# Picking the rows of two experts at once, with the scatter laid between the two turns of a mixture-of-experts kernel

## The chip, the cores and the metric

The kernel runs on one core of one Trainium2 chip. The metric is the device time of one execution in microseconds. The span of the profile runs from the first to the last instruction on the core and is a little shorter.

## What is computed

One layer of a bidirectional encoder on 256 tokens of width 1024, all in float32: a Fourier mixer and a windowed attention side by side, their projection, and then a mixture of experts. The last part is where nearly all of the time goes: 32 experts with 4 MB x 2 of gate-and-up weights and 4 MB of down weights each, of which every token uses 4.

```python
h2 = rmsnorm(x, norm2[l]).reshape(b * s, d)
logits = h @ w_router + b_router
top_vals, top_idx = lax.top_k(logits, 4)          # of 32 experts
gates = jax.nn.softmax(top_vals, axis=-1)
...
xb = h_pad[tok]                                    # the rows of one expert
gu = xb @ w_gate_up[e] + b_gate_up[e]              # 1024 -> 2048
g = jnp.minimum(gu[:, ::2], SWIGLU_LIMIT)
up = jnp.clip(gu[:, 1::2], -SWIGLU_LIMIT, SWIGLU_LIMIT)
act = g * jax.nn.sigmoid(g * SWIGLU_ALPHA) * (up + 1.0)
return act @ w_down[e] + b_down[e]                 # 1024 -> 1024
...
x = x + moe_ffn(...)                               # gated sum over the experts of a token
```

## The kernel before

Everything up to the router (the first 120 us) is untouched by the change, except for the layout of a few tiles. Then the kernel walks over the experts in pairs: `g` counts pairs, `p` is 0 or 1 and `i = 2 * g + p` is the expert. One expert takes at most 64 tokens (`SLOTS`) at a time, and with this input one walk over the 32 experts is enough. The first pair and the last pair are written out, the 14 between are a loop.

TensorE does these steps for an expert, in this order:

- `gate_up`: 32 matmuls of the 64 picked rows (`xe`, stationary) with 512 columns of weights each, into `bank[0]` and `bank[1]`. One 1 MB unit of weights (`gu`, a ring of 16) serves four of them. Two matmuls use one half of the array's columns each.
- `scatter_rows` of the expert before: 4 matmuls that add its output `y_sb`, by the matrix `scatter`, onto the sums in banks 4 to 7.
- `turn`: 4 transposes for each of two halves of the gate-and-up result, which ScalarE has copied into `gu_sb`. They go to `bank[2]` and `bank[1]`.
- `pick` of the next expert: 16 matmuls, `h2` stationary (128x128), the one-hot matrix `hot` moving (64 columns), into `bank[0]`. ScalarE copies it to `xe`.
- `gates_by_slot`: two transposes of `hot_gate`, from which ScalarE makes `scatter`.
- `down`: 16 matmuls, with one 1 MB unit of down weights (`dn`, a ring of 4) for four of them, into `bank[3]`. Units 0 and 1 need the first half of the activations, units 2 and 3 the second.

A float32 matmul shows as two records in the trace, a transpose as one.

VectorE makes the activations out of the turned halves: `inputs` for a half adds the bias (`guf`), limits (`gate_c`, `up_c`) and multiplies (`prod`); ScalarE's tanh gives `half_sig`; `outputs` for a half makes `ae`, the stationary operand of `down`. It runs `inputs` for both halves and then `outputs` for both. GpSimd makes `hot` and `hot_gate` from a table, `picks`, with one copy and two comparisons each.

SyncE issues every transfer on one queue. A unit of `gu` for expert i+2 is asked for when the `gate_up` of expert i has used its slot, a unit of `dn` for expert i+1 when the `down` of expert i has used its slot. For each expert the `gu` units stand first and the `dn` units behind them; in the last two pairs that ask for any, it is the other way round:

```python
with sp.Fori(0, pairs_less_3) as g:
    for p in range(2):
        next_gu(g, p)
        next_dn(g, p)
with sp.Fori(pairs_less_3, pairs_less_1) as g:
    for p in range(2):
        next_dn(g, p)
        next_gu(g, p)
next_dn(pairs_less_1, 0)
```

So the very last weights to come are the four `dn` units of expert 31.

Of the kernel before, what the change touches and what calls it, by code (L numbers as in the profile page):

```python
# [113 lines left out]
def hybrid_layer(nc, x, norm1, w_in, q_norm, k_norm, sinks, rel_bias, w_fourier, g_fourier_out, g_attn_out,  # L114
# [37 lines left out]
    xe = sb("xe", [KD, SLOTS], F32, 177.5)  # L152
# [11 lines left out]
    hot = sb("hot", [NT, SLOTS], F32, 198.5)  # L164
# [9 lines left out]
    trips = sb("trips", [4], I32, 206.8125)  # L174
    pick_now = sb("pick_now", [2, 2 * NT], F32, 206.84375)
    rel_sb = sb("rel_sb", [HQ], F32, 206.875)
# [26 lines left out]
    first_slots = cells(NT)  # L203
# [131 lines left out]
    def _(pool):  # L335
# [21 lines left out]
        def pick(which, j, steps):  # L357

            nc.gpsimd.tensor_copy(pick_now[:, which, :], picks[:, bass.ds(j, 1), :].rearrange("p a n -> p (a n)")).then_inc(pool_step, 1)  # L359

            pool.wait_ge(pool_step, steps)
            pool.sem_inc(pool_turn, 1)

        def tokens(j, steps):

            pick(0, j, steps)
            for t in range(NT):
                last = nc.gpsimd.tensor_scalar(hot[:, t, :], iota[:, 0:SLOTS], pick_now[:, 0, t:t + 1], None, ALU.is_equal)  # L368
            last.then_inc(hot_ready, 1)

        def gates(j, steps):

            pick(1, j, steps)
            for t in range(NT):
                last = nc.gpsimd.tensor_scalar(hot_gate[:, t, :], iota, pick_now[:, 1, t:t + 1], pick_now[:, 1, NT + t:NT + t + 1],  # L375
                                               ALU.is_equal, ALU.mult)
# [5 lines left out]
        pool.wait_ge(rows_ps, 1)  # L382
        tokens(1, 3)
        pool.wait_ge(s["trips_ready"], 1)
        last_trip = load_count(pool, 2)
        with pool.Fori(0, last_trip) as i:

            pool.wait_ge(rows_ps, i + 2)
            tokens(i + 2, i * 2 + 4)

            pool.wait_ge(scat_ps, i + 1)
            gates(i + 1, i * 2 + 5)
# [3 lines left out]
    def _(a):  # L396
# [109 lines left out]
        def iteration(g, p, more=True):  # L506
# [13 lines left out]
            if more:  # L520
                rows(i + 1)
# [23 lines left out]
    def _(v):  # L545
# [163 lines left out]
        step(nc.vector.tensor_scalar(first_slots, key[:, :, 0], -1.0, None, ALU.add))  # L709
        for t in range(NT):  # L710
            ins = nc.vector.tensor_scalar(hot[:, t, :], c("iota")[:, 0:SLOTS], first_slots[:, t:t + 1], None, ALU.is_equal)  # L711
# [44 lines left out]
        def iteration(g, p):  # L756
# [24 lines left out]
    def _(pe):  # L781
# [222 lines left out]
        pick(0)  # L1004

        def gate_up(g, p, first=False):

            i = 2 * g + p
            pe.wait_ge(rows_copied, i + 1)
            if not isinstance(i, int) or i > 0:  # L1010
                pe.wait_ge(turned_read, 2 * i)
            for k in range(GU_UNITS):
                slot = GU_UNITS * p + k
                pe.wait_ge(gu_in[slot], 16 * g + 16)
                for n in range(4):
                    ins = mm(bank[n // 2][SLOTS * (n % 2):SLOTS * (n % 2 + 1), :], xe[:, k, :], gu[slot][:, n * HALF:(n + 1) * HALF],  # L1016
# [7 lines left out]
        def scatter_rows(i):  # L1024
# [3 lines left out]
            for t in range(NT):  # L1028
# [3 lines left out]
            ins.then_inc(scattered, 1)  # L1032

        def turn(i):

            for a in range(2):
                pe.wait_ge(gu_copied, 2 * i + (a + 1))
                by_part = gu_sb[:, a, :].rearrange("q (p r j) -> q j r p", r=2, j=2)
                for j in range(2):
                    for r in range(2):  # L1040
# [72 lines left out]
```

## Time and profile before

| | us |
|---|---|
| median of three runs | 1073.72 |
| lowest and highest of them | 1072.8, 1074.0 |
| profiled execution, its device time | 1072.18 |
| its span | 1070.3 |
| TensorE busy | 1018.1 (95%) |
| VectorE, ScalarE, GpSimd busy | 163.4, 147.3, 96.2 |

The transfers move 418.62 MB, 391 GB/s over the span. Busy time of TensorE is that of pipelined matmuls whose ends are modelled, so that it is no measure of how much it has left. A record of the waits or of the chain that ended last says more.

### The profile page before, as it was taken

The page shows a single profiled execution, that of the slowest core. Times are in us where ns is not written, and L with a number is a line of the kernel's source. Part 1 is how long each engine was busy: PE and PEld are TensorE (multiplying, and loading weights), DVE is VectorE, ACT ScalarE, POOL GpSimd, SP SyncE. Part 2 cuts the span into 40 slices and gives each one's busy share as a digit, 9 for nine tenths or more (in the row PEclk, how much of TensorE's full clock was granted, in tenths as well). Part 3 has the DMA queues.
Part 4 walks back from the last instruction along what each step waited for, and adds up shares of the span by engine and source line. Part 5 has one row for each costly group of instructions (what it writes and reads, how often), then busy time and mean ns, then how long its engine had stood idle before and what let it go on. Part 6 is the DMA issues. An engine that isn't in the chain of part 4 may idle for free.

```text
span 1070.3 us, 14131 instructions
## 1 busy us (share of the span) xinstructions
PE 1018.1 (95%) x5157; PEld 465.3 (43%) x5157; DVE 163.4 (15%) x440; ACT 147.3 (14%) x318; POOL 96.2 (9%) x206
## 2 busy tenths in 40 slices
PE   7999899999999999999999999999999999999996
PEld 4756544444444444444444433444444443344442
DVE  1341311111111111111111101111111110111111
ACT  1162111111111110111111001011111101011111
POOL 0100100000111111111110011111111001111110
PEclk9999799999999999999999999999999999999998
DMA  7983479999999999999999999999999999999992
GB/s 293 363 326 157 197 296 400 421 421 421 422 422 423 422 422 422 422 422 422 422 422 421 423 423 421 421 422 423 422 422 422 423 422 422 421 421 422 422 422 116
DMA packets 62008, 418.62 MB, mean 391 GB/s; under 512 B 7912, under 2 KB 9600, under 8 KB 12712
## 3 DMA queue, kind: packets, MB, share of 16 engines
q1 hardware_dynamic: 61992, 418.39, 94.6%
q8 instruction: 11, 0.18, 0.1%
q14 instruction: 5, 0.04, 0.0%
HBM read 417.30 MB, written 1.06 MB: 391 GB/s over the span
## 4 chain that ended last, share of the span: by engine, by line
PE 46%; DMA 25%; SPq 25%; issue 2%; DVE 1%; ACT 0%; DVEq 0%; POOL 0%
DMA dn<-in_w_down_dram 25%; PE bank L1016 17%; SPq L236 16%; PE bank L1054 11%; SPq L239 9%; PE bank L998 5%; PE bank L910 3%; PE bank L1030 2%; PE bank L825 1%; PE bank L1042 1%; PE bank L842 1%; PE bank L826 1%; PE bank L896 1%; PE bank L882 1%; PE bank L990 0%
## 5 line engine op out<-in xcount | busy, mean ns | idle before, releaser
L1016 PE MATMUL bank<-gu,xe 128*64 128x512 f32 x2048 | 446.6, 594 | 0.7 <-ACT xe L398 0.7
L1016 PEld LDWEIGHTS bank<-gu,xe 128*64 128x64 f32 x2048 | 147.5, 137 | 293.8 <-issue 292.9
L1054 PE MATMUL bank<-dn,ae 128*64 128x512 f32 x1024 | 240.4, 603 | 31.6 <-DMA dn<-in_w_down_dram 29.1
L740 DVE TENSOR_TENSOR guf<-bank,b_gu 128x512 f32<-128x512 f32 x64 | 44.0, 688 | 803.7 <-PE bank L1042 803.5
L1054 PEld LDWEIGHTS bank<-dn,ae 128*64 128x64 f32 x1024 | 67.7, 137 | 181.6 <-issue 128.2
L998 PE MATMUL bank<-hot,h 128*128 128x64 f32 x1024 | 121.3, 278 | 0.3 <-DVE hot L711 0.3
L998 PEld LDWEIGHTS bank<-hot,h 128*128 128x128 f32 x1024 | 120.5, 197 | 0.7 <-DVE hot L711 0.7
L398 ACT ACTIVATE gu_sb<-bank 128x512 f32<-128x512 f32 x64 | 38.3, 598 | 412.2 <-PE bank L1016 412.2
L359 POOL COPY pick_now<-picks 128x4 f32 (+1 forms) x64 | 12.2, 190 | 812.6 <-PE bank L998 806.7
L1030 PE MATMUL bank<-y_sb,scatter 64*128 64x512 f32 x256 | 63.6, 615 | 0.7 <-ACT y_sb L398 0.7
L398 ACT ACTIVATE y_sb<-bank 128x512 f32<-128x512 f32 x32 | 19.1, 598 | 248.0 <-PE bank L1054 248.0
L375 POOL TENSOR_SCALAR hot_gate<-const,pick_now 128x128 f32<-128x128 f32 x64 | 50.3, 791 | 6.9 <-POOL pick_now L359 6.9
L519 ACT ACTIVATE half_sig<-gate_c 128x256 f32<-128x256 f32 x64 | 26.7, 418 | 138.6 <-DVE gate_c L742 138.6
L1042 PEld LDWEIGHTS bank<-const,gu_sb 128*128 128x128 f32 x256 | 33.3, 210 | 24.5 <-issue 23.5
L1030 PEld LDWEIGHTS bank<-y_sb,scatter 64*128 64x128 f32 x256 | 22.0, 186 | 41.8 <-issue 40.2
L1042 PE MATMUL bank<-const,gu_sb 128*128 128x128 f32 x256 | 39.6, 297 | 0.0
L910 PE MATMUL bank<-w_out_sb,mix_t 128*128 128x512 f32 x64 | 28.4, 596 | 0.0
L368 POOL TENSOR_SCALAR hot<-const,pick_now 128x64 f32<-128x64 f32 x64 | 27.4, 440 | 6.7 <-POOL pick_now L359 6.7
L746 DVE SCALAR_TENSOR_TENSOR prod<-up_c,gate_c 128x256 f32<-128x256 f32 x64 | 27.2, 425 | 2.5
L753 DVE SCALAR_TENSOR_TENSOR ae<-half_sig,prod 128x256 f32<-128x256 f32 x64 | 24.1, 419 | 0.0
L398 ACT ACTIVATE xe<-bank 128x512 f32<-128x512 f32 x32 | 19.1, 598 | 35.3 <-PE bank L998 35.3
L742 DVE TENSOR_SCALAR gate_c<-guf 128x256 f32<-128x256 f32 x64 | 18.8, 294 | 2.2
(137 smaller groups left out, 319.2 us busy)
## 6 DMA issues: line engine op xcount, KB each, us to landing
gu<-in_w_gate_up_dram SPq DMA_DIRECT2D x256, 1024.0 KB, 26.2
dn<-in_w_down_dram SPq DMA_DIRECT2D x128, 1024.0 KB, 25.9
w_in_sb<-in_w_in_dram SPq DMA_DIRECT2D x8, 640.0 KB, 10.3
w_out_sb<-in_w_out_dram SPq DMA_DIRECT2D x1, 4096.0 KB, 16.1
toep<-bias_rows_dram SPq DMA_DIRECT2D x1, 1536.0 KB, 8.0
const<-in_consts_dram SPq DMA_DIRECT2D x1, 1152.0 KB, 10.2
x_sb<-in_x_dram SPq DMA_DIRECT2D x2, 512.0 KB, 3.9
out_dram<-out_sb SPq DMA_DIRECT2D x4, 256.0 KB, 2.5
```

What stands on the lines that cost most here:

```text
L236: sp.dma_start(gu[slot][:, :], w_gu_v[bass.ds(e, 1), k].rearrange("a p n -> (a p) n")).then_inc(gu_in[slot], 16)
L239: sp.dma_start(dn[u][:, :], w_dn_v[bass.ds(e, 1), u].rearrange("a p n -> (a p) n")).then_inc(dn_in[u], 16)
L368: last = nc.gpsimd.tensor_scalar(hot[:, t, :], iota[:, 0:SLOTS], pick_now[:, 0, t:t + 1], None, ALU.is_equal)
L375: last = nc.gpsimd.tensor_scalar(hot_gate[:, t, :], iota, pick_now[:, 1, t:t + 1], pick_now[:, 1, NT + t:NT + t + 1], ALU.is_equal, ALU.mult)
L398: return nc.scalar.activation(dst, src, ACT.Copy, **k)
L740: nc.vector.tensor_tensor(guf[:, :].rearrange("p (j c s) -> p j c s", j=2, c=4), T, bias, ALU.add).then_inc(turned_read, 1)
L910: ins = mm(bank[4 + 2 * t + h][:, :], mix_t[:, t, k, :], w_out_sb[:, k, h * 512:(h + 1) * 512], start=start and k == ks[0], stop=stop and ...
L998: ins = mm(bank[0][:, k * SLOTS:(k + 1) * SLOTS], h2[:, t, k * P:(k + 1) * P], hot[:, t, :], start=t == 0, stop=t == NT - 1)
L1016: ins = mm(bank[n // 2][SLOTS * (n % 2):SLOTS * (n % 2 + 1), :], xe[:, k, :], gu[slot][:, n * HALF:(n + 1) * HALF], start=k == 0, stop=k = ...
L1030: ins = mm(acc(t, h)[:, :], scatter[SLOTS * h:SLOTS * (h + 1), t * P:(t + 1) * P], y_sb[SLOTS * h:SLOTS * (h + 1), :], start=False, stop=F ...
L1042: ins = tr(bank[2 - a][:, at:at + P], by_part[:, j, r], ident)
L1054: ins = mm(bank[3][SLOTS * n:SLOTS * (n + 1), :], ae[:, u // 2, r, u % 2, :], dn[u][:, r * D + n * HALF:r * D + (n + 1) * HALF], start=u = ...
```

## The change

Three things. The rows of both experts of a pair are picked in one go: `hot` has 128 columns, the matmuls of `pick` have 128 moving columns, and they are done once in a pair, behind the turns of its second expert (and once ahead of the loop). The result takes two banks (3 and 0), each copied by ScalarE as soon as its half is there, and `xe` holds both experts. TensorE's `scatter_rows` is cut by token tile, one part behind each turn, so that the first turn comes right behind `gate_up`. VectorE does `outputs` of a half right behind its `inputs`. The program of SyncE, which issues the transfers, is the same.

```diff
@@ vector
             for a in range(2):
                 inputs(i % E, a, 2 * i + a)
-            if not isinstance(i, int) or i > 0:
-                v.wait_ge(dn_used, 2 * DN_UNITS * g + DN_UNITS * p)
-            for a in range(2):
+                if a == 0 and (not isinstance(i, int) or i > 0):
+                    v.wait_ge(dn_used, 2 * DN_UNITS * g + DN_UNITS * p)
                 outputs(a, 2 * i + a)
@@ vector, ahead of the experts
-        for t in range(NT):
-            ins = nc.vector.tensor_scalar(hot[:, t, :], c("iota")[:, 0:SLOTS], first_slots[:, t:t + 1], None, ALU.is_equal)
+        for t in range(NT):
+            for n in range(2):
+                ins = nc.vector.tensor_scalar(hot[:, t, n * SLOTS:(n + 1) * SLOTS], c("iota")[:, 0:SLOTS], first_slots[:, t, n:n + 1], None, ALU.is_equal)
@@ tensor
-        def pick(j):
-
-            for k in range(KD):
-                for t in range(NT):
-                    ins = mm(bank[0][:, k * SLOTS:(k + 1) * SLOTS], h2[:, t, k * P:(k + 1) * P], hot[:, t, :],
-                             start=t == 0, stop=t == NT - 1)
-            ins.then_inc(rows_ps, 1)
+        def pick():
+
+            for b in range(2):
+                for k in range(4):
+                    for t in range(NT):
+                        ins = mm(bank[3 - 3 * b][:, k * SLOTS2:(k + 1) * SLOTS2], h2[:, t, (4 * b + k) * P:(4 * b + k + 1) * P], hot[:, t, :],
+                                 start=t == 0, stop=t == NT - 1)
+                ins.then_inc(rows_ps, 1)
...
             gate_up(g, p, first)
-            if not first:
-                scatter_rows(i - 1)
-            turn(i)
-            if more:
-                pe.wait_ge(hot_ready, i + 1)
-                pick(i + 1)
+            for a in range(2):
+                turn(i, a)
+                if not first:
+                    scatter_rows(i - 1, range(a, a + 1))
+            if p == 1 and more:
+                pe.wait_ge(hot_ready, g + 1)
+                pick()
+                pe.wait_ge(rows_copied, 2 * g + 3)
             gates_by_slot(i)
             down(g, p)
@@ scalar
-        def rows(j):
-
-            a.wait_ge(rows_ps, j + 1)
-            copy(xe[:, :, :], bank[0][:, :].rearrange("p (k n) -> p k n", k=KD)).then_inc(rows_copied, 1)
+        def rows(g):
+
+            for b in range(2):
+                a.wait_ge(rows_ps, 2 * g + (b + 1))
+                copy(xe[:, 4 * b:4 * b + 4, :, :], bank[3 - 3 * b][:, :].rearrange("p (k e n) -> p k e n", k=4, e=2)).then_inc(rows_copied, 1)
...
-            if more:
-                rows(i + 1)
+            if p == 1 and more:
+                rows(g + 1)
```

How the instructions stand on TensorE in the loop, for the first expert of a pair, from behind its `gate_up` to its `down`. Before (L1030 is the scatter, L1042 a turn, L998 the pick, L1063 the gates, L1054 the down matmuls):

```order
L1030 MATMUL bank<-y_sb,scatter 128x512 [waits scat_sb,y_copied]
L1030 MATMUL bank<-y_sb,scatter 128x512 x3
L1037 REGISTER_ALU
L1042 MATMUL bank<-const,gu_sb 128x128 [waits gu_copied]
L1042 MATMUL bank<-const,gu_sb 128x128 x3
L1037 REGISTER_ALU
L1042 MATMUL bank<-const,gu_sb 128x128 [waits gu_copied]
L1042 MATMUL bank<-const,gu_sb 128x128 x3
L998 MATMUL bank<-hot,h_91 128x64 [waits hot_ready]
L998 MATMUL bank<-hot,h_91 128x64 x15
L1063 MATMUL bank<-const,hot_gate 128x128 [waits turned_read,gates_by_token]
```

And now (L1037 is the scatter, L1049 a turn, L1070 the gates):

```order
L1049 MATMUL bank<-const,gu_sb 128x128 [waits gu_copied]
L1049 MATMUL bank<-const,gu_sb 128x128 x3
L1037 MATMUL bank<-y_sb,scatter 128x512 [waits scat_sb,y_copied]
L1037 MATMUL bank<-y_sb,scatter 128x512
L1049 MATMUL bank<-const,gu_sb 128x128 [waits gu_copied]
L1049 MATMUL bank<-const,gu_sb 128x128 x3
L1037 MATMUL bank<-y_sb,scatter 128x512 [waits scat_sb,y_copied]
L1037 MATMUL bank<-y_sb,scatter 128x512
L1070 MATMUL bank<-const,hot_gate 128x128 [waits turned_read,gates_by_token]
```

The scatter has moved from ahead of the first turn to behind each turn, and the pick is gone from this expert.

The second expert of a pair, at the same place of TensorE's program, now ends with the pick of the next pair (L1004), with 128 columns, and has a wait for ScalarE's copy behind it:

```order
L1037 MATMUL bank<-y_sb,scatter 128x512 [waits scat_sb,y_copied]
L1037 MATMUL bank<-y_sb,scatter 128x512
L1004 MATMUL bank<-hot,h_91 128x128 [waits hot_ready]
L1004 MATMUL bank<-hot,h_91 128x128 x15
L1070 MATMUL bank<-const,hot_gate 128x128 [waits turned_read,gates_by_token,rows_copied]
```

VectorE, the last expert, from the product of its first half. Before (L740 to L746 are `inputs`, L753 is `outputs`):

```order
L746 SCALAR_TENSOR_TENSOR prod<-up_c,gate_c 128x256 [waits moe_step]
L737 REGISTER_ALU
L740 ISA [waits turned]
L740 TENSOR_TENSOR guf<-bank,b_gu 128x512
L742 TENSOR_SCALAR gate_c<-guf 128x256 [waits turned_read]
L743 TENSOR_SCALAR up_c<-guf 128x256
L745 ISA [waits gate_ready]
L746 SCALAR_TENSOR_TENSOR prod<-up_c,gate_c 128x256 [waits moe_step]
L762 REGISTER_ALU
L752 REGISTER_ALU [waits sig_ready,dn_used]
L753 SCALAR_TENSOR_TENSOR ae<-half_sig,prod 128x256 [waits moe_step]
```

And now (L746 to L752, and L759):

```order
L752 SCALAR_TENSOR_TENSOR prod<-up_c,gate_c 128x256 [waits moe_step]
L768 REGISTER_ALU
L758 REGISTER_ALU [waits sig_ready,dn_used]
L759 SCALAR_TENSOR_TENSOR ae<-half_sig,prod 128x256 [waits moe_step]
L743 REGISTER_ALU
L746 ISA [waits turned]
L746 TENSOR_TENSOR guf<-bank,b_gu 128x512
L748 TENSOR_SCALAR gate_c<-guf 128x256 [waits turned_read]
L749 TENSOR_SCALAR up_c<-guf 128x256
```

The first half's `ae` stood behind all the work on the second half and now stands ahead of it; it waits there for ScalarE's tanh of its own half.

## Rows read from the trace of the kernel before

**Rows 1.** Stretches of time: each engine's busy us, clock, DMA share, GB/s.

```profile
core 0: us, PE busy (x) PEld busy (x) DVE busy (x) ACT busy (x) POOL busy (x), PEclk, DMA share, GB/s
134.00:160.00 26.00, 25.98 (x116) 11.14 (x118) 3.81 (x10) 2.90 (x6) 1.64 (x5) 1.00 0.75 296
500.00:600.00 100.00, 94.11 (x482) 39.08 (x480) 11.41 (x30) 11.11 (x22) 8.22 (x18) 1.00 1.01 422
1040.00:1070.00 30.00, 21.25 (x92) 7.36 (x88) 5.09 (x12) 3.99 (x8) 0.00 (x0) 0.89 0.38 153
```

**Rows 2.** The chain that ended last, expert 4: start us, us, what.

```profile
247.76 13.73 PE bank L1016 x64
261.49 1.92 PE bank L1030 x8
264.57 3.52 PE bank L998 x32
268.32 7.02 PE bank L1054 x32
```

**Rows 3.** Timeline of TensorE, experts 25 and 26: start, us, work [idle before].

```profile
863.35 13.90 PE L1016 MATMUL bank<-gu,xe 128*64 128x512 f32 x64
...
893.17 13.90 PE L1016 MATMUL bank<-gu,xe 128*64 128x512 f32 x64
...
921.23 1.94 PE L1054 MATMUL bank<-dn,ae 128*64 128x512 f32 x8 [0.46 <-DMA dn<-in_w_down_dram]
```

**Rows 4.** The chain again, experts 27 and 31 and the end.

```profile
923.17 13.73 PE bank L1016 x64
...
1033.45 13.73 PE bank L1016 x64
...
1053.72 8.62 PE bank L1054 x32
1063.02 2.01 PE bank L1030 x8
```

**Rows 5.** Stretches at the end, columns as in the first group.

```profile
1045.00:1050.00 5.00, 5.00 (x28) 2.10 (x24) 0.01 (x1) 1.20 (x2) 0.00 (x0) 1.00 0.69 285
1050.00:1055.00 5.00, 1.95 (x9) 0.82 (x9) 3.79 (x10) 1.11 (x3) 0.00 (x0) 0.84 0.00 0
1055.00:1060.00 5.00, 5.00 (x20) 1.48 (x18) 0.00 (x0) 0.00 (x0) 0.00 (x0) 0.82 0.01 3
```

**Rows 6.** Timeline, expert 31, from its last gate-up matmuls to its down.

```profile
1046.46 0.60 ACT L398 ACTIVATE gu_sb<-bank 128x512 f32<-128x512 f32 x1 [12.36 <-PE bank L1016]
...
1049.04 1.23 PE L1042 MATMUL bank<-const,gu_sb 128*128 128x128 f32 x8
1049.99 0.69 DVE L740 TENSOR_TENSOR guf<-bank,b_gu 128x512 f32<-128x512 f32 x1 [23.62 <-PE bank L1042]
...
1051.04 0.42 ACT L519 ACTIVATE half_sig<-gate_c 128x256 f32<-128x256 f32 x1 [3.21 <-DVE gate_c L742]
1051.24 0.43 DVE L746 SCALAR_TENSOR_TENSOR prod<-up_c,gate_c 128x256 f32<-128x256 f32 x1
...
1053.17 0.75 DVE L753 SCALAR_TENSOR_TENSOR ae<-half_sig,prod 128x256 f32<-128x256 f32 x2
```

**Rows 7.** The chain in the first stages: other float32 matmuls with 128x128 weights.

```profile
52.55 3.65 PE bank L853 x16
...
83.52 3.52 PE bank L882 x32
...
121.00 7.10 PE bank L998 x32
```

**Rows 8.** Timeline ahead of the first pick.

```profile
118.04 0.58 PE L973 MATMUL bank<-route,const 128*128 128x32 f32 x2 [3.33 <-DVE route L693]
...
120.53 0.42 DVE L711 TENSOR_SCALAR hot<-const,small 128x64 f32<-128x64 f32 x2
```

**Rows 9.** Two stretches of TensorE's clock, columns as in the first group.

```profile
118.00:120.00 2.00, 1.96 (x10) 1.96 (x11) 1.88 (x5) 0.00 (x0) 0.00 (x0) 0.53 1.01 426
...
132.00:134.00 2.00, 2.00 (x11) 0.59 (x8) 0.00 (x0) 0.00 (x0) 0.00 (x0) 1.00 0.07 12
```

More of the change, by code:

```diff
@@ L163, in hybrid_layer @@
     half_sig = sb("half_sig", [2, 4 * SLOTS], F32, 196.5)
-    hot = sb("hot", [NT, SLOTS], F32, 198.5)
+    hot = sb("hot", [NT, SLOTS2], F32, 206.1875)
     junk = sb("junk", [FW], F32, 199)
@@ L355, in _, with pick @@
         iota = c("iota")
-        def pick(which, j, steps):
-            nc.gpsimd.tensor_copy(pick_now[:, which, :], picks[:, bass.ds(j, 1), :].rearrange("p a n -> p (a n)")).then_inc(pool_step, 1)
+        def pick(to, j, n, steps):
+            nc.gpsimd.tensor_copy(pick_now[:, to:to + n, :].rearrange("p a n -> p (a n)"), picks[:, bass.ds(j, n), :].rearrange("p a n -> p (a n)")).then_inc(pool_step, 1)
             pool.wait_ge(pool_step, steps)
@@ L364, in tokens @@
         def tokens(j, steps):
-            pick(0, j, steps)
-            for t in range(NT):
-                last = nc.gpsimd.tensor_scalar(hot[:, t, :], iota[:, 0:SLOTS], pick_now[:, 0, t:t + 1], None, ALU.is_equal)
+            pick(0, j, 2, steps)
+            for n in range(2):
+                for t in range(NT):
+                    last = nc.gpsimd.tensor_scalar(hot[:, t, n * SLOTS:(n + 1) * SLOTS], iota[:, 0:SLOTS], pick_now[:, n, t:t + 1], None, ALU.is_equal)
             last.then_inc(hot_ready, 1)
         def gates(j, steps):
-            pick(1, j, steps)
+            pick(2, j, 1, steps)
             for t in range(NT):
-                last = nc.gpsimd.tensor_scalar(hot_gate[:, t, :], iota, pick_now[:, 1, t:t + 1], pick_now[:, 1, NT + t:NT + t + 1],
+                last = nc.gpsimd.tensor_scalar(hot_gate[:, t, :], iota, pick_now[:, 2, t:t + 1], pick_now[:, 2, NT + t:NT + t + 1],
                                                ALU.is_equal, ALU.mult)
@@ L381, in _ @@
         gates(0, 2)
-        pool.wait_ge(rows_ps, 1)
-        tokens(1, 3)
         pool.wait_ge(s["trips_ready"], 1)
[L385 to L392, printed above, removed]
+        last_pair = load_count(pool, 0)
+        with pool.Fori(0, last_pair) as g:
+            pool.wait_ge(rows_ps, 2 * g + 2)
+            pool.sem_inc(pool_turn, 1)
+            tokens(2 * g + 2, 3 * g + 3)
+            for n in range(1, 3):
+                pool.wait_ge(scat_ps, 2 * g + n)
+                pool.sem_inc(pool_turn, 1)
+                gates(2 * g + n, 3 * g + (3 + n))
+        pool.wait_ge(scat_ps, 2 * last_pair + 1)
+        pool.sem_inc(pool_turn, 1)
+        gates(2 * last_pair + 1, 3 * last_pair + 3)
     @block.scalar
@@ L1022, in gate_up, with scatter_rows @@
                     begin_sums()
-        def scatter_rows(i):
+        def scatter_rows(i, tiles=range(NT)):
             pe.wait_ge(y_copied, i + 1)
             pe.wait_ge(scat_sb, i + 1)
-            for t in range(NT):
+            for t in tiles:
                 for h in range(2):
@@ L1031, in scatter_rows, with turn @@
                              start=False, stop=False, skip_group_check=True)
[L1032 to L1040, printed above, removed]
-                        at = (2 * j + r) * P
-                        ins = tr(bank[2 - a][:, at:at + P], by_part[:, j, r], ident)
-                ins.then_inc(turned, 1)
+            if t == NT - 1:
+                ins.then_inc(scattered, 1)
+        def turn(i, a):
+            pe.wait_ge(gu_copied, 2 * i + (a + 1))
+            by_part = gu_sb[:, a, :].rearrange("q (p r j) -> q j r p", r=2, j=2)
+            for j in range(2):
+                for r in range(2):
+                    at = (2 * j + r) * P
+                    ins = tr(bank[2 - a][:, at:at + P], by_part[:, j, r], ident)
+            ins.then_inc(turned, 1)
         def down(g, p):
```

20 lines of the change are left out of this document (11 added, 9 removed).

## The prediction, made before the changed kernel was run

> **What bounds the kernel now.** I read the stretches of time first. In the middle of the run the DMA engines are busy all the time and move 422 GB/s [rows 1]: there the kernel takes what its weights take. One unit of weights, 1.049 MB, is 2.485 us, and an expert has twelve, 29.8 us. The timeline agrees: gate-up of expert 25 starts at 863.35 and that of expert 26 at 893.17 [rows 3], 29.82 us, and a `down` unit has a short wait for its transfer ahead of it (0.46 us in the row).
>
> The chain that ended last shows a second regime. In an early expert TensorE has no wait at all: gate-up 13.73, scatter 1.92, then 1.16 to the pick (the turns), 3.52 of pick and 0.23 of gates (3.75 from the start of the pick to that of `down`), and `down` 7.02 [rows 2]. The next gate-up starts at 268.32 + 7.02, 27.58 us after this one. That is less than 29.8, so TensorE slowly works off what had been loaded ahead, and from then on it waits about 2.2 us per expert. The third regime is the end: from 923.17 to 1033.45 there are four experts in 110.28 us [rows 4], 27.57 each, TensorE bound again. This is where SyncE changes its order, so that a `down` no longer has to wait behind the gate-up weights of the next expert, and one expert's worth of those, 19.9 us of transfers, is given up as reserve.
>
> So the question isn't what TensorE saves per expert, but which end is later: that of the transfers, or that of TensorE. The stretch 1045 to 1050 has the DMA engines busy for 0.69 of it, and nothing after it but the output [rows 5]: the last weights are there at 1048.4. TensorE starts the last `down` at 1053.72, ends it 8.62 later and the sums of the last scatter end at 1065.0 [rows 4]. Before, the transfers have 5 us to spare at the last `down`, and 13.9 us lie between the last byte and the end of that `down`. TensorE's work sets the end; the transfers stand not far behind.
>
> **What the change costs and saves, by stage.**
>
> *The pick.* Two picks of 64 columns become one of 128. The trace has no float32 matmul with 128x128 weights and 128 columns, but both neighbours [rows 7]: 64 columns take 3.52 / 32 = 110 ns a record (in another place, and so does the pick itself in rows 2), 256 columns 3.65 / 16 = 228 ns. Two cycles a column at 2.4 GHz would be 213 ns for 256 and 53 for 64, so that the 110 ns at 64 columns isn't the stream of columns but the weights, and 128 columns need 107 for their stream. I take 110 ns and 3.5 us for the pair; the upper bound is 228 ns and 7.3 us, as dear as the two picks before.
>
> *The order of turns and scatter.* The first turn now needs ScalarE's copy right after the gate-up. It starts at 1046.46 and takes 0.60 [rows 6], up to 1047.06, and gate-up ends at 1047.18: with a semaphore's way I take 0.1 us of wait. The scatter, cut in two, stays 1.92.
>
> *The activations.* For the first expert of a pair no pick covers them any more. From the start of the first turn to the first `guf` it is 0.95 us (1049.04 to 1049.99), then tanh ends at 1051.46 and the product at 1051.67, an `ae` takes about 0.4, and TensorE starts 0.17 after it (the first of the two ends near 1053.55, `down` starts at 1053.72) [rows 4, 6]: 0.95 + 1.68 + 0.4 + 0.2 = 3.2 us from the first turn. TensorE's own work meanwhile is 0.58 + 0.96 + 0.58 + 0.96 + 0.23 = 3.3 us. Just covered; if it is not, the price is the difference, some tenths. The second half has all of the first two `down` units (3.5 us) for 2.3 us of VectorE. ScalarE's copy of the picked rows, 0.6 us, comes behind the second tanh and while the second half of the pick runs.
>
> *An expert on TensorE:* first of a pair 27.58 - 3.52 + 0.1 = 24.2 us, second 27.7 us; 51.9 a pair, against 59.7 of transfers. So in the middle the saved 3.3 us a pair only lengthen the wait for weights: worth nothing, 7.8 us of waits a pair in place of 4.5.
>
> *The start.* VectorE makes four pieces of `hot` in place of two (0.42 us for two [rows 8]), which puts off the first pick by up to 0.4 us, and with it everything. The transfers are short of work from 134 to 160 [rows 1], as the gate-up of expert 0 sets their slots free; that isn't changed. The `down` of expert 0 comes some 1.5 us sooner, which closes part of what gap is left after 160. I set the two against each other: the end of the transfers stays at 1048.4, give or take 1.
>
> *The end.* TensorE leaves the middle where the last `down` unit of expert 26 landed, at 921.2 [rows 3], as before. Experts 27 to 30 are two firsts and two seconds: 103.7 us in place of 110.3, and gate-up of expert 31 starts at 1026.9. Its last weights have only the four `dn` units behind them: 1048.4 - 4 x 2.485 = 1038.5 at the earliest. The same reckoning puts the last unit of expert 26, with 52 units after it, at 919.2, and it was seen at 921.2; so up to 2.0 later. TensorE wants that unit at 1026.9 + 7/8 x 13.73 = 1038.9. With the middle of both, gate-up ends at 1041.4 and not at 1047.2: **5.8 us**. From there to the last `down` it was 6.53 (1047.19 to 1053.72) and will be 3.4: **3.1 us**. The last `down` took 8.62 where 7.02 is usual, since the clock was down to 0.84 and 0.82 of full [rows 5] behind the idle time ahead of it; with 3.4 us full of work this goes: **1.6 us**. It then runs from 1044.8 to 1051.8. Its last unit of weights has landed by 1048.5, so the transfers would allow 1050.2; they nearly bind, and cap any further gain. The 8.0 us behind it (copy, scatter, output) stay.
>
> Sum: 10.5 us off the span, 1059.8. The profiled execution had 1072.18 with a span of 1070.3, and so 1061.7; the median of the runs was 1.5 above it: **1063.2 us**.
>
> **A rule against it.** At the start TensorE stood idle for 3.33 us [rows 8], and then ran at 0.53 of full, the lower level, and was back at full by 132 [rows 9]: up to 13 us at 1.2 GHz. The change makes such gaps: in the middle, TensorE reaches the `down` of a pair's first expert 1.8 + 13.7 + 3.4 = 18.9 us after the landing of the last unit before it, and the next one lands 29.8 - 7.5 = 22.4 us after it: 3.5 us idle, once a pair. The Trainium skill (TensorE: Matmul & The Clock Gate, HAM oscillation — how this bites in real kernels) tells of just such a kernel, whose waits for weights were long enough to drop the clock at every one of them. By that rule the saved work would be paid back in slow matmuls at every pair; by my sum it is not paid for, since the slow ones fall into time that would be waited away.
>
> **The rivals.**
> - *The slow clock outlasts the wait.* x us at half clock cost x/2. A pair has 7.8 us to spare, so the transfers stay ahead up to x = 15.6 us. At 13 us, as at the start, a pair has 58.4 us of work, and only the end may feel it, where the gap ahead of expert 26's `down` still slows the gate-up of 27: up to 4 us of the gain lost, 1067. **Chance 0.08.**
> - *Slower than before.* The same at x = 20 us: 61.9 us a pair, 2.2 us more than the transfers, some ten pairs between 300 and 920, 22 us lost against 10.5 won: 1085. It decides from x = 17.7 (1.05 us a pair), and nothing in the trace shows the low level for so long under gate-up matmuls. **0.05.**
> - *The pick is as dear as two.* At 228 ns a record the second of a pair takes 31.5 us, and four experts at the end 111.4, 1.1 longer than before; what comes behind gate-up still gives 3.1 + 1.6. Gain 3.6, 1070.1. The 64-column rows speak against it. **0.09.**
> - *Nothing happens*, because the transfers bound the end anyway or end later by what TensorE gives. The 5 us between the last byte and the last `down` speak against. 1073.7. **0.08.**
> - *As forecast*, 1060.5 to 1066: **0.70.**
>
> **How the numbers follow.** Faster by over 0.2% (2.1 us, about what can be told from no change) are the forecast, the first and the third rival, 0.87; the same 0.08; slower 0.05. The range goes from 1060.5, where the transfers cap the gain, to 1070.5, which takes in the dear pick; outside it are the slow case, no change, and a little below.
>
> **What would show it.** In the changed profile: records of the pick at 110 to 120 ns with 128 columns; pairs of 59.7 us in the middle at 422 GB/s; a wait near 3.5 us ahead of every second `down`, and whether the clock drops there; the last weights in at about 1048; gate-up of expert 31 starting near 1027 with a wait of a microsecond or so on its last units; 3.4 us from its end to the last `down`, which takes 7.0; 8.0 behind it. I am wrong if the transfers end later than 1050, if the first `down` of a pair waits for `ae`, or if a pair in the middle takes over 60 us.

## The result: 1060.4 us, 3 us below the forecast and just outside its range

| | before | changed |
|---|---|---|
| median, us | 1073.86 | 1060.39 |
| lowest and highest of four | 1072.8, 1076.71 | 1058.4, 1061.61 |
| profiled execution, device time and span | 1072.18, 1070.3 | 1058.4, 1056.3 |
| ratio | | 0.9874, 95% interval 0.9849 to 0.9898 |

The kernel got faster, as forecast; 10.5 us were forecast and 13.5 came. The chain of the changed kernel that ended last, from where TensorE leaves the middle (L1023 is gate-up, L1004 the pick, L1061 the `down`, L1037 the scatter, L1049 the turns; compare with [rows 2, 4]):

```profile
915.92 1.94 PE bank L1061 x8
917.86 13.73 PE bank L1023 x64
935.07 3.77 PE bank L1004 x32
939.05 7.02 PE bank L1061 x32
946.07 13.73 PE bank L1023 x64
963.65 7.02 PE bank L1061 x32
970.67 13.73 PE bank L1023 x64
...
1008.91 26.60 DMA gu<-in_w_gate_up_dram
1035.55 1.94 PE bank L1023 x8
1041.34 7.04 PE bank L1061 x32
1049.05 2.01 PE bank L1037 x8
```

Expert 27, with a pick, takes 28.2 us and expert 28, without, 24.6. The last gate-up waits for its last unit of weights, and its end, 1037.49, is set by the transfers, as the middle is. Behind it stand 3.85 us to the `down`, 7.04 for it and 7.92 to the end. The stretches at the end (columns as in [rows 1]; compare with [rows 5]):

```profile
1040.00:1045.00 5.00, 5.00 (x24) 1.69 (x26) 2.43 (x7) 0.69 (x2) 0.00 (x0) 1.00 0.75 310
1045.00:1050.00 5.00, 4.30 (x20) 1.36 (x18) 0.00 (x0) 0.60 (x1) 0.00 (x0) 1.00 0.00 0
```

The last byte is in at 1043.75 (the transfers are busy for 0.75 of the stretch from 1040, and for nothing of the next) and not at 1048.4. That is the part that the forecast did not have, and it comes from the start. Timeline of TensorE there, and two stretches (compare with [rows 7 to 9]):

```profile
121.11 5.19 PE L1004 MATMUL bank<-hot,h 128*128 128x128 f32 x32 [0.51 <-DVE hot L717]
126.99 3.65 PE L1023 MATMUL bank<-gu,xe 128*64 128x512 f32 x16 [0.69 <-ACT xe L402]
...
139.00 10.52 PE L1023 MATMUL bank<-gu,xe 128*64 128x512 f32 x48
...
152.58 7.09 PE L1061 MATMUL bank<-dn,ae 128*64 128x512 f32 x32 [1.09 <-DVE ae L759]
```

```profile
118.00:120.00 2.00, 2.00 (x11) 2.00 (x12) 1.90 (x6) 0.00 (x0) 0.00 (x0) 0.50 1.01 426
124.00:126.00 2.00, 2.00 (x20) 2.00 (x19) 0.00 (x0) 0.60 (x1) 0.00 (x0) 1.00 0.61 250
```

The clock is low here too at 118, but full again by 124, in the middle of the first pick. That pick takes 5.19 us where the single one took 7.10; the first two units of gate-up, now at full clock, take 3.65, and the remaining six start at 139.00 where they stood at 142.3. The `down` of expert 0 comes 5 us sooner, 3.3 of them by the start and the rest since no pick stands ahead of it. The stretch from 160 to 168, where the transfers had short pauses before, shows what that does, first before and then changed:

```profile
160.00:168.00 8.00, 8.00 (x40) 2.73 (x38) 0.00 (x0) 0.60 (x1) 1.10 (x2) 1.00 0.94 345
```

```profile
160.00:168.00 8.00, 8.00 (x40) 2.65 (x38) 0.00 (x0) 0.31 (x1) 0.00 (x0) 1.00 1.02 424
```

Last, the middle, first expert of a pair, at its `down`:

```profile
848.83 1.94 PE L1061 MATMUL bank<-dn,ae 128*64 128x512 f32 x8 [2.83 <-DMA dn<-in_w_down_dram]
```

That is the wait that was forecast at 3.5 us. From 371 on there are ten such waits, of 2.83 to 2.87 us, and the clock fell behind every second of them. Two stretches, behind the waits that end at 431.29 and at 490.97:

```profile
432.00:436.00 4.00, 4.00 (x16) 1.13 (x12) 0.00 (x0) 0.00 (x0) 0.00 (x0) 0.68 1.01 420
492.00:496.00 4.00, 2.84 (x14) 0.51 (x10) 0.00 (x0) 0.00 (x0) 0.00 (x0) 1.00 1.01 420
```

The transfers move 420 GB/s in both: the slow matmuls stand ahead of weights that are not there yet. In e1, the same kernel once more, the clock fell behind seven of the ten, and the time was the same.

### The profile page after: what moved, and what is told of

Read it like the earlier page. It is cut to its first block, busy times and chain, and to the rows that moved or that the text cites. A ratio compares the mean times of both kernels' runs of the same rounds, so it can differ in the third digit from the quotient of the medians.

```text
span 1056.3 us, 13080 instructions
## 1 busy us (share of the span) xinstructions
PE 982.2 (93%) x4645; PEld 409.6 (39%) x4645; DVE 171.4 (16%) x442; ACT 146.9 (14%) x318; POOL 92.2 (9%) x185
## 3 DMA queue, kind: packets, MB, share of 16 engines
HBM read 417.30 MB, written 1.06 MB: 396 GB/s over the span
## 4 chain that ended last, share of the span: by engine, by line
PE 38%; SPq 29%; DMA 29%; issue 2%; DVE 1%; ACT 0%; DVEq 0%; POOL 0%
DMA dn<-in_w_down_dram 25%; SPq L236 19%; PE bank L1023 14%; PE bank L1061 10%; SPq L239 8%; PE bank L915 3%; DMA gu<-in_w_gate_up_dram 3%; PE bank L1004 2%; PE bank L1037 2%; PE bank L847 1%; PE bank L1049 1%; DMA w_in_sb<-in_w_in_dram 1%; PE bank L830 1%; PE bank L901 1%; PE bank L887 1%
## 5 line engine op out<-in xcount | busy, mean ns | idle before, releaser
L1023 PE MATMUL bank<-gu,xe 128*64 128x512 f32 x2048 | 445.4, 592 | 0.7 <-ACT xe L402 0.7
L1061 PE MATMUL bank<-dn,ae 128*64 128x512 f32 x1024 | 245.4, 618 | 53.4 <-DMA dn<-in_w_down_dram 52.3
L1023 PEld LDWEIGHTS bank<-gu,xe 128*64 128x64 f32 x2048 | 146.8, 137 | 293.2 <-issue 291.1
L746 DVE TENSOR_TENSOR guf<-bank,b_gu 128x512 f32<-128x512 f32 x64 | 44.0, 687 | 781.9 <-PE bank L1049 781.9
L1061 PEld LDWEIGHTS bank<-dn,ae 128*64 128x64 f32 x1024 | 69.1, 140 | 207.8 <-issue 126.9
L359 POOL COPY pick_now<-picks 128x4 f32 (+2 forms) x47 | 9.0, 191 | 809.6 <-PE bank L1070 800.4
L1037 PE MATMUL bank<-y_sb,scatter 64*128 64x512 f32 x256 | 72.0, 640 | 0.7 <-ACT y_sb L402 0.7
L1004 PEld LDWEIGHTS bank<-hot,h 128*128 128x128 f32 x512 | 59.7, 195 | 12.4 <-issue 11.4
L1004 PE MATMUL bank<-hot,h 128*128 128x128 f32 x512 | 62.8, 282 | 0.5 <-DVE hot L717 0.5
L402 ACT ACTIVATE y_sb<-bank 128x512 f32<-128x512 f32 x32 | 19.1, 597 | 272.4 <-PE bank L1061 272.4
L1049 PEld LDWEIGHTS bank<-const,gu_sb 128*128 128x128 f32 x256 | 35.7, 209 | 49.7 <-ACT gu_sb L402 26.2
L1049 PE MATMUL bank<-const,gu_sb 128*128 128x128 f32 x256 | 47.9, 309 | 0.0
L759 DVE SCALAR_TENSOR_TENSOR ae<-half_sig,prod 128x256 f32<-128x256 f32 x64 | 29.2, 456 | 2.6
L752 DVE SCALAR_TENSOR_TENSOR prod<-up_c,gate_c 128x256 f32<-128x256 f32 x64 | 27.2, 425 | 2.5
L369 POOL TENSOR_SCALAR hot<-const,pick_now 128x64 f32<-128x64 f32 x60 | 25.1, 439 | 3.1 <-POOL pick_now L359 3.1
L402 ACT ACTIVATE xe<-bank 128x512 f32<-128x512 f32 x32 | 19.1, 597 | 43.3 <-PE bank L1004 43.3
L1037 PEld LDWEIGHTS bank<-y_sb,scatter 64*128 64x128 f32 x256 | 19.4, 184 | 9.5 <-ACT y_sb L402 1.6
```

Of the source, the lines that this page charges most:

```text
L402: return nc.scalar.activation(dst, src, ACT.Copy, **k)
L746: nc.vector.tensor_tensor(guf[:, :].rearrange("p (j c s) -> p j c s", j=2, c=4), T, bias, ALU.add).then_inc(turned_read, 1)
L759: nc.vector.scalar_tensor_tensor(out=ae[:, a, :, :, :].rearrange("p j h s -> p (j h s)"), in0=half_sig[:, a, :], scalar=1.0, in1=prod[:, a ...
L1004: ins = mm(bank[3 - 3 * b][:, k * SLOTS2:(k + 1) * SLOTS2], h2[:, t, (4 * b + k) * P:(4 * b + k + 1) * P], hot[:, t, :], start=t == 0, sto ...
L1037: ins = mm(acc(t, h)[:, :], scatter[SLOTS * h:SLOTS * (h + 1), t * P:(t + 1) * P], y_sb[SLOTS * h:SLOTS * (h + 1), :], start=False, stop=F ...
L1049: ins = tr(bank[2 - a][:, at:at + P], by_part[:, j, r], ident)
```

## The experiments

The kernels of one group ran on the same chip: e1 to e4, e5 to e8, e9 to e12, e13 to e16. Each group had its own runs of the kernel before, with medians of 1074.2, 1073.9, 1072.9 and 1073.7, so that a difference between two groups is uncertain by a microsecond or more. In the traces, the start moves by 1 or 2 us from run to run, and in four of the 18 by 6 or 7 (e3, e7, e11 and e12; the last section shows it): their rows stand that much later, and the profiled executions of e3 and e12, 1081.63 and 1079.34 us, are long for their groups.

**e1, the changed kernel once more.** 

> The changed kernel once more, for its spread and for a second look at the start. In its first trace TensorE was back at full clock 124 us in, in the middle of the first pick, where the kernel before had to wait until 131; the first pick took 5.2 us in place of 7.1 and the last byte of weights was in 4.7 us sooner. Theory A, the 128 columns of the first pick bring the clock back sooner, and the start moves the whole stream of weights: clock at full by about 124 again, last gate-up ends near 1037.5 in the profile, 1060.4 us. Theory B, it was chance (where the idle time ahead of the pick happened to fall): in another profile the clock comes back near 131 and the end is 3 to 5 us later; the four times so far, 1058.4 to 1061.6, would then be two groups.

1060.14 us, ratio 0.9879 (0.9851 to 0.9907). Its first pick took 5.45 us, and the gate-up behind it ran at full clock. The other kernels with a first pick of 128 columns and nothing done to the idle time ahead of it have it at 5.2 to 6.2 us, and the two with 64 columns (before and e2) at 7.09: not chance. The last byte came 916.7 us behind the start of gate-up of expert 0, as in the first trace (1043.7 - 127.0). Nine of the changed kernel's ten times lie from 1058.4 to 1061.6, one group and not two; the last section comes back to the tenth, 1067.37.

**e12, the first pick in matmuls of 64 columns**, the test of what brings the clock back.

```diff
+                    for part in range(parts):       # 2 in the first pick, 1 in all others
+                        ... hot[:, t, part * n:(part + 1) * n]
```

> The changed kernel with its first pick, and this one alone, cut into matmuls of 64 columns (64 records in place of 32, same rows). Theory A, it is the wider stream of columns that brings the clock back during the first pick: the clock now stays at its lower level through all of it, 64 x 222 ns = 14.2 us, gate-up of expert 0 starts 9 us later than in the changed kernel and still at the low clock, and the end is 9 to 12 us later, 1069 to 1072. Rival B, the clock comes back a few us after the idle time whatever runs: some 15 records at 222 ns and the rest at 115, 8.9 us, and the end 3 to 4 us later, 1064.

1069.95 us, 9.8 above e1. Timeline of TensorE and the stretch over the pick:

```profile
128.37 13.92 PE L1006 MATMUL bank<-hot,h 128*128 128x64 f32 x64 [0.51 <-DVE hot L717]
142.97 6.25 PE L1026 MATMUL bank<-gu,xe 128*64 128x512 f32 x16 [0.69 <-ACT xe L402]
```

```profile
128.00:142.00 14.00, 13.63 (x64) 13.64 (x64) 2.96 (x28) 0.60 (x1) 1.87 (x3) 0.50 0.34 140
```

The lower level holds for all of the 14 us and into the gate-up, though TensorE is busy throughout. In e1 the same weights with 128 columns had the clock back within the pick. It isn't the late start of this trace: e3 and e7 have that too, and their first picks took 5.25 and 5.17 us. Theory A holds. Not all of the 9.8 us is the clock, though: at 110 ns a record the 64 records would have taken 7.0 us at full clock, an estimate, where the 32 wide ones take 3.8.

**e13, the kernel before with a wide first pick.**

```diff
+                    if isinstance(j, int) and j == 0 and k < KD - 1:
+                        ... hot[:, t, :].unsqueeze(1).broadcast_to([P, 2, SLOTS]) ...
```

> The kernel before, with nothing changed but the moving operand of its very first pick: 128 columns (the 64 twice over) in 14 of its 16 matmuls; what is computed stays the same. Theory A, the start accounts for its share by the clock alone: full clock comes back in the middle of that pick, it takes 5.2 to 5.9 us in place of 7.1, expert 0 is 3 us earlier, the stream of weights with it, and since TensorE leaves the middle with a landing, the end as well: 1070.5 to 1071.5 us. Rival B, in the kernel before the end is TensorE's and a sooner start is lost in the middle: 1073 to 1074.

1070.29 us, ratio 0.9968 (0.9956 to 0.9980), 3.4 us (2.1 to 4.7) better than before by matmuls that compute half of their columns for nothing.

```profile
121.92 5.96 PE L999 MATMUL bank<-hot,h 128*128 128x128 f32 x28 [0.20 <-DVE hot L711]
127.72 0.56 PE L1002 MATMUL bank<-hot,h 128*128 128x64 f32 x4
```

The pick took 6.4 us, longer than the 5.2 to 5.9 expected, and the first two units behind it 3.65 in place of 5.13. Counted from the second router matmuls (113.69, and 112.78 before), the six units that free slots start 2.2 us sooner, and the span ends 2.3 us sooner. So a sooner start is not lost in the middle, even where TensorE sets the last stage.

**e14, every pick in the pairs done twice.**

```diff
             if p == 1 and more:
                 pe.wait_ge(hot_ready, g + 1)
+                ... the 32 records of the pick once more, no signal ...
                 pick()
```

> The changed kernel with every pick in the pairs done twice (same rows, same results): 3.8 us more for each second expert, so that a pair costs TensorE what it did with single picks, while order, halves and start stay as changed. Theory A, what the pair pick saves in the loop matters only in the last four experts: experts 27 and 29 lose 3.8 us each, 7.6 in all, the reserve there is under a microsecond, so gate-up of expert 31 starts 5 to 7.6 us later and the end is 1065.5 to 1068. Rival B, the saved time is waited away at the end as well: 1060 to 1062. The idle time ahead of a second expert's down goes, so the clock should be a little higher.

1067.82 us, 7.7 above e1, at the clock 0.995. The chain at the end, L1086 being the extra pick:

```profile
992.77 3.77 PE bank L1086 x32
996.54 3.57 PE bank L1004 x32
...
1031.94 13.73 PE bank L1023 x64
...
1049.52 7.04 PE bank L1061 x32
```

The change does 16 picks where there were 32, and 15 more are here again. Only those of experts 27 and 29 are felt. Each takes 31.8 us and not 28.2, since the second of two picks in a row takes 3.57: 7.2 us added, 7.7 measured. In the middle a pair still takes 59.65 us.

**e2, the order and the halves alone**, with single picks.

```diff
-            if not first:
-                scatter_rows(i - 1)
-            turn(i)
+            for a in range(2):
+                turn(i, a)
+                if not first:
+                    scatter_rows(i - 1, range(a, a + 1))
```

> The kernel before with the order alone changed: scatter laid between the turns and the activations finished half by half, one pick of 64 columns per expert as before. Theory A: the first pick has 64 columns, so the clock comes back near 131 and the last byte is in near 1048 as before; an expert costs TensorE 0.4 us more than 27.6 (the cut scatter and the wait for the first copy, as seen in the changed kernel), 1.8 us in the last four, and behind the last gate-up 2.7 and 1.6 us are won: 1071.3 us. Theory B for the start: the clock may come back sooner here too, and then the end is still TensorE bound and moves by at most as much as the gate-up of expert 0 does. Rival C, the order is what gave the change its whole gain: 1061 us.

1070.80 us, ratio 0.9962 (0.9944 to 0.9979). As theory A has it: first pick 7.09 us, last `down` 3.9 us behind the gate-up.

**e3, the pair pick alone**, with the old order on TensorE and VectorE.

> The change without the new order: rows of two experts picked together, but the scatter ahead of both turns and the activations of both halves made before either is finished. Theory A: the start is as in the changed kernel (full clock near 124), the last gate-up is bound by its weights and ends near 1037.5 in the profile, then 6.5 us to the last down and 8.6 for it (clock low again) and 8.0 behind: 1062.6 to 1064.8 us, some 4 above the changed kernel. If the start is not earlier with 128 columns, it is 1066 or more. Rival C, the order gave it all: 1073.

1075.73 us, ratio 1.0014 (0.9998 to 1.0030): no gain, and no theory had it. Timeline of TensorE at the `down` of a first expert, and a stretch within it:

```profile
507.28 9.89 PE L1062 MATMUL bank<-dn,ae 128*64 128x512 f32 x32 [2.70 <-DVE ae L759]
```

```profile
510.00:515.00 5.00, 5.00 (x20) 1.55 (x18) 0.00 (x0) 0.00 (x0) 0.00 (x0) 0.70 1.02 423
```

With the pick gone nothing covers the activations, TensorE waits 2.70 us (and 0.57 shortly before, ahead of the gates), the clock falls, and the `down` takes 9.89 in place of 7.02. A pair takes 58.0 us (479.69 to 537.70), hardly under the 59.7 of its transfers. At the end, where TensorE should run ahead, experts 27 to 30 take 115.9 us (927.02 to 1042.88) against 110.3 before.

**e5, fillers in that wait:** six matmuls of no use ahead of the `down` of first experts and of the last.

```diff
             gates_by_slot(i)
+            if p == 0 or not more:
+                for n in range(6):
+                    mm(bank[3][:, :], ident, h2[:, 0, 0:HALF], start=True, stop=True)
             down(g, p)
```

> The pair pick with the old order (the kernel that took 1075.7 us), with six matmuls of no use (float32, 512 columns, results overwritten) ahead of the down where nothing covers the activations: first experts of a pair and the last expert. They fill the 2.7 us in which TensorE waits for ae and take nothing from its work. Theory A, that wait is harmful because the clock falls to its lower level behind it: the down of those experts takes 7.1 us in place of 9.8, a first expert 27.5 in place of 30.3, TensorE leaves the middle with the last down unit of expert 26 again and the end is 1064 to 1067 us. Rival B, the wait itself is the cost and the clock does not matter: still 1073 to 1078.

1076.74 us: no gain. But the trace has the clock at 0.995 and the `down` at 7.02, and the fillers at more than their hole:

```profile
1024.51 5.15 PE bank L1089 x12
1029.66 7.02 PE bank L1062 x32
```

They took 2.5 us more than the wait (5.15 - 2.70), and the full clock gave 2.8 (9.89 - 7.02). The time fell where rival B had it, but with fillers of this size both theories give it, so that the experiment decides nothing.

**e9, three fillers in place of six.** 

> The pair pick with the old order once more, with three matmuls of no use in place of six: the six took 5.2 us (0.43 a record, two records each), 2.5 more than the 2.7 us of wait that they were to fill, and so ate what the full clock gave. Three take 2.6 us. Theory A, the low clock behind the wait for ae is what costs (2.8 us in each such down): a first expert takes 27.5 us, a pair 55.1 in place of 58.0, TensorE waits for weights again in the middle, and the end is 1064 to 1067 us. Rival B, the wait alone is to blame: 1073 or more.

1068.73 us, ratio 0.9969 (0.9949 to 0.9989): 7.0 better than e3 by useless work alone, or 5.6 if each is taken against its own group's kernel before; 1.7 above what was expected. The chain at the end:

```profile
968.51 7.09 PE bank L1062 x32
975.59 13.73 PE bank L1024 x64
...
1048.57 2.58 PE bank L1089 x6
1051.15 7.04 PE bank L1062 x32
```

A first expert takes 27.6 us and not 30.3; in the traces experts 27 to 30 give 5.5 us and the last `down` 1.4. So a third to nearly a half of the 15.6 us between e3 and the changed kernel is the clock. The rest goes in the main with the wait itself, which e9 fills and doesn't remove: experts 27 to 30 take 110.4 us in e9 and 105.4 in the changed kernel, and from the last gate-up to its `down` it is 6.6 and 3.85.

**e4, the halves undone** in the changed kernel, the order on TensorE kept.

```diff
-                if a == 0 and (not isinstance(i, int) or i > 0):
-                    v.wait_ge(dn_used, ...)
-                outputs(a, 2 * i + a)
+            ... wait, then outputs of both halves
```

> The changed kernel with only the VectorE part undone: inputs of both halves, then outputs of both. The first ae comes about 4.7 us behind the start of the first turn and not 3.0, where no pick covers it (first experts of a pair, and the last expert): each first expert costs TensorE 0.9 us more. In the middle that is waited away anyway. At the end experts 28 and 30 lose it, most of it into the wait for the last gate-up weights, and expert 31 loses 0.9 in full; if the idle time there drops the clock again, 1 to 2 us on top. 1061.3 to 1063.5 us. Rival: no difference, 1060.4, if the weights of the last down bind.

1065.02 us, 4.9 above e1, where 1.2 to 3.4 was expected. The wait of 0.87 us ahead of each uncovered `down` is there, here that of expert 28 in the timeline of TensorE:

```profile
967.86 2.37 PE L1062 MATMUL bank<-dn,ae 128*64 128x512 f32 x10 [0.87 <-DVE ae L759]
```

The spans of the two traces are 5.9 us apart (1062.2 and 1056.3), and what these waits at the end add is 2.6 of it, as expected. The other 3.3 come from the start, where a stretch over the `down` of expert 0 (columns as in [rows 1]) reads:

```profile
156.00:162.00 6.00, 6.00 (x24) 1.94 (x22) 0.00 (x0) 0.00 (x0) 0.00 (x0) 0.78 1.04 340
```

In expert 0 the wait for `ae` is 2.70 us (1.09 in the changed kernel) and the clock falls behind it. The `down` that frees the slots for the next weights is late, the last byte is in at 1047.2 where it was 1043.75, and TensorE leaves the middle at 921.2 where it was 917.9. The size was missed in the same place as in the prediction: the start.

**e7 and e15, the biases of `down` added in expert 1** and not in expert 0.

```diff
                 if first and k == 1:
                     begin_sums()
+                if isinstance(i, int) and i == 1 and k == 1:
+                    add_biases()      # the four matmuls with b_down_sb, out of begin_sums
```

> The changed kernel with the four matmuls that add the biases of down (4.2 us on TensorE) moved from the gate-up of expert 0 into that of expert 1. The transfers stand idle for some 6 us in expert 0 (136.5 to 142.3) as no slot is free. Theory A, the end moves with the start of the stream: the gap shrinks by 4.2 us and the end comes 4 us sooner, 1056. Rival B, the time comes back as idle transfers in expert 1 or TensorE's own work at the end binds: 1058 to 1060.

> The late biases once more; its six runs lay between 1057.0 and 1065.4. In the profiled one the routing came 7 us late (119.98 against 112.56 for the second router) and the last byte 929.7 us behind it, against 931.2 in the changed kernel. Theory A, the moved biases give little by themselves: the transfers idle in expert 0 for less, but the gap comes back behind it: 1059 to 1060. Theory B, the 4 us are there and the late routing hid them: median near 1057.

1060.13 us (1057.01 to 1065.37), then 1056.72 (1056.02 to 1060.51, ratio 0.9843, 0.9831 to 0.9856). The second set has none of the late starts of the first. It is 3.4 us below e1, theory B of the second text, but the two sets differ by as much. And from the second router matmuls to the end of the span the two traces take 942.9 and 944.5 us, where the changed kernel's take 943.7 and 944.0. What the moved biases are worth by themselves is not settled.

**e6, e8, e10, e11 and e16, matmuls of no use in TensorE's idle time ahead of the routing**, to keep the clock up for the first pick. e8, e11 and e16 have the late biases too.

```diff
+        for n in range(7):            # 7 in e6 and e8, 3 in e10, e11 and e16
+            mm(bank[7][:, :], ident, x_sb[:, 1, 0:HALF], start=True, stop=True)
         pe.wait_ge(s["sel_ready"], 1)
...
+        for n in range(2):            # e16 alone
+            mm(bank[3][:, :], ident, x_sb[:, 1, 0:HALF], start=True, stop=True)
         pe.wait_ge(s["first_hot"], 1)
```

> The changed kernel with seven matmuls of no use (512 columns) in the 3.3 us in which TensorE waits for the routing, ahead of the rank matmuls. Theory A, the idle time there is what puts the first pick at the lower clock, and the end of the kernel moves one for one with the start: clock stays at full, the first pick takes 3.8 us in place of 5.2 to 5.6, gate-up of expert 0 starts 2 to 3 us earlier, and so do the last byte and the end: 1057 to 1058.5 us. Rival B, the start does not matter since TensorE and the transfers have slack later: 1060 as before.

e6, 1059.08 us (6 runs, 1058.81 to 1067.63; 1060.14 for e1): the first pick took 3.84 us, but seven matmuls last 6.2 us in a hole of 3.3, and the rank matmuls came 2.6 us late. Gate-up of expert 0 starts 14.4 us behind the router, as without.

> The changed kernel with three matmuls of no use in the idle time ahead of the routing result, in place of seven (they took 6.2 us and put the rank matmuls off by 2.6 us, which ate the gain). Theory A: rank matmuls 5.3 us behind the start of the last router matmuls as without, clock full, pick 3.8 us, gate-up of expert 0 some 2 us sooner, and the last byte and the end with it: 1058 us. Rival B: slack later takes it, 1060.

e10, 1060.01 us: three fit the hole, the rank matmuls run at full clock, and behind 1.76 us of idle time ahead of the pick the clock fell again (5.47 us for the pick). Neither moved the start, and so neither tests what it was for; both missed the gain that was expected.

> Both of the two before it. Theory A, they add up: 6 to 7 us off the changed kernel, 1053 to 1054.5 us. Rival B, TensorE's chain in the last four experts binds before that (it had a microsecond of wait on the last gate-up weights, and it starts from where the middle ends): no less than either alone.

> The late biases with the three matmuls. With seven it took 1056.3. Theory A: another 2 us sooner, 1054. Rival B: TensorE's chain over the last four experts, which had no wait for weights left in that run, starts from the last down unit of expert 26 and moves with the stream too, so nothing speaks for a floor here but a gate-up of expert 0 that would free slots before SyncE has seen the count of trips: 1056.

e8, both edits: 1056.31 us, ratio 0.9834 (0.9818 to 0.9850), above the 1053 to 1054.5 that adding the two would have given. e11: 1060.97 (1055.73 to 1064.96), with a late start in the profiled run and its pick at 6.79 us.

> Late biases, three matmuls of no use ahead of the rank matmuls and two more ahead of the first pick, where 1.8 us of idle time let the clock fall again with three alone (the pick took 5.5 to 6.8 us). Theory A: no fall, pick 3.8 us, gate-up of expert 0 starts 13 us behind the second router and not 14.4, and the end is 1.5 us sooner than with the seven matmuls (1056.3): 1054.5 to 1055.5. Rival B: it makes no difference to seven, 1056 to 1057.

e16: 1054.59 us, ratio 0.9827 (0.9813 to 0.9841), the best of all, 19.1 below the kernel before and some 5.6 below e1. Timeline at its start:

```profile
121.35 3.84 PE L1012 MATMUL bank<-hot,h 128*128 128x128 f32 x32
125.87 3.65 PE L1033 MATMUL bank<-gu,xe 128*64 128x512 f32 x16 [0.69 <-ACT xe L402]
133.09 10.52 PE L1033 MATMUL bank<-gu,xe 128*64 128x512 f32 x48
```

The pick has no idle time ahead of it and runs at full clock throughout, and with the biases gone from ahead of them the six units that free slots start at 133.1 and not at 139.0. Counted from the second router matmuls they start 6.2 us sooner, and the median is 5.6 us lower. That five fillers are better than the seven of e8 is not shown: the two intervals overlap.

## Why the prediction missed, point by point

- **The start was the failing step.** It set 0.4 us of dearer `hot` against a shorter gap after 160, put nothing down for the clock in the first pick, and left the end of the transfers "at 1048.4, give or take 1". It was 1043.75. The wider first pick brought the clock back: 1.9 us in the pick and 1.5 in the first two units (e12 and e13 show the cause, and e13 that this alone is worth 2.1 to 4.7 us). The six units start 3.3 us sooner, and the rest of the 4.7 is the pauses up to 168 that closed. So gate-up of expert 31 ended 9.7 us sooner (1047.18 and 1037.49), where the sum had 5.8. The rows had a sign of it: 7.10 us for the first pick and 3.52 for a later one of the same shape [rows 2, 7].
- **The pick:** 110 ns a record forecast, 3.77 / 32 = 118 measured, far from the 228 of the third rival. The step was right.
- **An expert on TensorE:** 24.2 and 27.7 forecast, 24.6 and 28.2 measured. The scatter in two parts costs 1.06 + 1.06 and not 1.92, the turns 0.68 each. Experts 27 to 30 took 105.4 us (917.86 to 1023.3) and not 103.7.
- **The middle** gave nothing, as forecast: 422 GB/s and 59.7 us a pair.
- **The end:** TensorE left the middle 5.3 us sooner (forecast 0, the consequence of the start), won 4.8 us in four experts (6.6) and lost 0.45 to the wait for the last weights; 2.7 us between gate-up and `down` (3.1), 1.6 at full clock (1.6). Together 14.0 us of span against 10.5; that it is no further off is luck in part, as the start gave 5.3 us more and the four experts 1.8 less. The cap by the transfers was put at the right place but too late, and the lower bound of the range with it.
- **The slow clock** as a rival: it does fall in the middle, and is waited away. Where a slow `down` is the last before experts 27 to 30 (e7 and e12), it took 10.0 us and not the 9.4 that its transfers take, 0.6 lost. But e3 shows a fall behind 2.7 us of idle time in a place where TensorE has little reserve: there the wait and the fall cost the whole gain. That the order is what makes the pair pick pay was not in the prediction. It reckoned the wait for `ae` with the new order alone, just covered or "some tenths", and the changed kernel bears that out; with the old order it is 2.7 us and 2.8 more of slow matmuls, every pair.
- **The rule on the slow clock** (the Trainium skill, TensorE: Matmul & The Clock Gate, HAM oscillation — how this bites in real kernels) tells of a kernel whose clock fell at every wait for its data. The traces here agree in part: it fell behind five of the ten waits of 2.8 us in the changed kernel and seven of the ten in e1, and behind the 2.70 us in e3 (0.70 of full). What decides behind which it falls stays open. e9 puts 5.6 to 7.0 us on the fall in e3. In the middle of the changed kernel it has no price.

## What to carry to other kernels

In this kernel, whose middle is bound by transfers, what frees the first slots sooner came back at the end at nearly its full time (e13: 2.2 us at the start, 2.3 at the end; e16: 6.2 and 5.6). So look first at what TensorE does, and at which clock, before slots begin to come free. Take work out of a stage only after asking what it covered: the pick of a first expert hid the activations, and without it the wait and the slow matmuls behind took back all that was saved, until the order was changed too. Fill a hole with useless matmuls only by their measured time: in a wait of 2.7 us three of them (2.58 us) won 5.6 to 7.0 us and six (5.15 us) nothing.

## What the runs showed that was not expected

TensorE was as busy in e12's first pick as in e1's, and yet the clock came back in one alone: 64 float32 matmuls (128x128 weights, 64 columns) ran back to back for 13.9 us at 0.50 of full, while with 128 columns it was at full within the 5.2 to 6.2 us of the pick. And the start of this kernel has a second such spot: in four of the 18 traces the clock fell at about 69 us, behind an idle time of some 1.5 us that the other traces have too, and stayed low until 82, through 32 records of 64 columns (6.93 us in e12, 3.68 in the changed kernel) and into the 512-column matmuls of the projection. All behind it came 6 or 7 us later. The stretch in e12, which has it:

```profile
68.00:84.00 16.00, 14.58 (x50) 11.21 (x51) 3.13 (x8) 7.62 (x29) 1.09 (x2) 0.57 0.48 197
```

The same stretch in the changed kernel's trace, which doesn't:

```profile
68.00:84.00 16.00, 14.88 (x87) 10.73 (x87) 2.50 (x7) 9.54 (x35) 0.54 (x1) 1.00 0.47 188
```

It would fit the single times some 7 us above their group (1067.37 in e1, 1080 of the kernel before), but those executions have no trace, so that this is not shown. What decides it in a given execution stays open.
